# A mixture-of-experts encoder step on one core: the last expert step adds its rows in PSUM, the closing norm reads the banks, and the last weights are loaded in smaller transfers

### What does this kernel compute?

```python
def rmsnorm(x, g):
    y = x * lax.rsqrt(jnp.mean(x * x, axis=-1, keepdims=True) + RMS_EPS)
    return y * g
...
    x = x + concat(rmsnorm(o_a), rmsnorm(o_b)) @ w_out
    # top-1 group of 4, then top-2 of its 8 experts; comb holds the weights, zero elsewhere
    for gi in range(N_GROUPS):
        gate, up = jnp.split(jnp.einsum('nd,edf->nef', t, w_gu[gi]), 2, axis=-1)   # t = rmsnorm(x), 1024 -> 2 x 256
        hmid = jax.nn.silu(gate) * up * comb[:, gi, :, None]
        out = out + jnp.einsum('nef,efd->nd', hmid, w_dn[gi])                      # 256 -> 1024
    x = x + out
    return rmsnorm(x, norm_final_g)
```

### What was edited?

In the last step the six 128x512 pieces of `X` are written by products with the identity into six banks (`kept_rows`: four of them ahead of the second half of gate/up, two between the down products), and the six combine products accumulate onto them. ScalarE squares each bank with a sum; VectorE multiplies each bank by the gain into `yo`; after the 1/sqrt, VectorE and ScalarE scale `yo`. The last step's swiglu, transposes and down products are split by j (the two halves of F). The second half of its gate/up loads is 8 transfers of 0.5 MB, and its down loads are 8 of 0.5 MB, j = 0 of all four experts first. The count of overflow rounds is read in step 2, and `X` is completed in SBUF only if there are such rounds.

```diff
+LAST = tuple((half, t) for half in range(2) for t in range(TT))
+        bR = [bT[0], bT[1], bC[0], bC[1], bG[0], bS[0]]
...
# SyncE
+                else:
+                    for h in range(WIDE):
+                        load_up_quarter(n, h, 2, ld_gu[1][h])
+                    for h in range(WIDE):
+                        load_up_quarter(n, h, 3, ld_end)
+                    sp.wait_ge(y_full, n)
+                    for h in range(WIDE):
+                        load_down_half(n, h, 0, ld_dn[h])
+                    for h in range(WIDE):
+                        load_down_half(n, h, 1, ld_dn_end)
...
+            sp.wait_ge(out_done, 1)
+            sp.dma_start(o["y_s"], yo[TT - 1]).then_inc(st_y, 16)
...
# ScalarE
+            def last_step():
+                n = QUADS - 1
+                act.wait_ge(y_full, n)
+                for j in range(FT):
+                    act.wait_ge(ht_full, n + j + 1)
+                    s.activation(hT[:, j, :], bS[0][:, j * P:(j + 1) * P], ACT.Copy).then_inc(ht_evac, 1)
+                act.wait_ge(y_half, n + 1)
+                act.wait_ge(c_full, 2 * TT * n)
+                s.activation(y_rows[:, 0:512], bO[0][:, :], ACT.Copy, scale=w_all[:, n:n + 1]).then_inc(y_evac_a, 1)
...
-            act.wait_ge(y2_done, 1)
-            for t in range(TT):
-                s.activation(yo[t], X[:, t, :], ACT.Square, accum_out=ss[:, t:t + 1]).then_inc(ss3_done, 1)
-            for t in range(TT):
-                act.wait_ge(out_done, t + 1)
-                act.dma_start(o["y_p"][t * P:(t + 1) * P, :] if t < QT else o["y_s"], yo[t]).then_inc(st_y, 16)
+            for i, (half, t) in enumerate(LAST):
+                act.wait_ge(c_full, 2 * TT * (QUADS - 1) + i + 1)
+                s.activation((oT_flat, oB_flat)[half][:, t * 512:(t + 1) * 512], bR[i][:, :], ACT.Square, accum_out=ss[:, half * TT + t:half * TT + t + 1]).then_inc(ss3_done, 1)
+            act.wait_ge(rs3_done, 1)
+            link(s.activation(yo[0], yo[0], ACT.Copy, scale=rs3[:, 0:1]))
+            act.dma_start(o["y_p"][0:P, :], yo[0]).then_inc(st_y, 16)
+            link(s.activation(yo[1][:, 0:512], yo[1][:, 0:512], ACT.Copy, scale=rs3[:, 1:2]))
+            act.wait_ge(out_done, 2)
+            act.dma_start(o["y_p"][P:2 * P, :], yo[1]).then_inc(st_y, 16)
...
# VectorE
+            def swiglu_last():
+                n = QUADS - 1
+                gl, bank = glu[n % 2], bG[0]
+                dve.wait_ge(gexp, n + 1)
+                for j in range(FT):
+                    gate, up = slice(j * P, (j + 1) * P), slice(F + j * P, F + (j + 1) * P)
+                    link(v.tensor_scalar_add(gl[:, gate], gl[:, gate], 1.0))
+                    link(v.reciprocal(gl[:, gate], gl[:, gate]))
+                    link(v.tensor_tensor(gl[:, gate], gl[:, gate], bank[:, gate], ALU.mult))
+                    if j == 0:
+                        dve.wait_ge(ht_full, n - 1)
+                    v.tensor_tensor(gl[:, up], gl[:, gate], bank[:, up], ALU.mult).then_inc(glu_done, 1)
...
+            def gained(i):
+                half, t = LAST[i]
+                cs = slice(512 * half, 512 * half + 512)
+                dve.wait_ge(ss3_done, i + 1)
+                return v.tensor_tensor(yo[t][:, cs], bR[i][:, :], gbc[:, cs], ALU.mult)
             dve.wait_ge(ld_gain, 32)
-            dve.wait_ge(ss3_done, TT)
+            for i in range(len(LAST) - 1):
+                gained(i)
+            dve.wait_ge(ss3_done, 2 * TT)
+            link(v.tensor_tensor(ss[:, 0:TT], ss[:, 0:TT], ss[:, TT:2 * TT], ALU.add))
             link(v.tensor_scalar(nv[:, 0:TT], ss[:, 0:TT], 1.0 / D, EPS, ALU.mult, ALU.add))
-            inv_sqrt(rs3[:, :], 0, TT)
-            for t in range(TT):
-                v.scalar_tensor_tensor(yo[t], X[:, t, :], rs3[:, t:t + 1], gbc, ALU.mult, ALU.mult).then_inc(out_done, 1)
+            inv_sqrt(rs3[:, :], 0, TT, rs3_done)
+            link(gained(len(LAST) - 1))
+            dve.wait_ge(rs3_done, 1)
+            v.tensor_scalar(yo[TT - 1], yo[TT - 1], rs3[:, TT - 1:TT], None, ALU.mult).then_inc(out_done, 1)
+            v.tensor_scalar(yo[1][:, 512:D], yo[1][:, 512:D], rs3[:, 1:2], None, ALU.mult).then_inc(out_done, 1)
...
# TensorE
+            def kept_rows(i):
+                half, t = LAST[i]
+                mm(bR[i][:, :], ident[:, :], X[:, t, 512 * half:512 * half + 512], True, False)
...
             def gate_up(n):
...
+                    if n == QUADS - 1 and half == 1:
+                        pe.wait_ge(c_evac, 2 * TT * n)
+                        for i in range(4):
+                            kept_rows(i)
+                        for h in range(WIDE):
+                            pe.wait_ge(ld_gu[1][h], n * 16 + 16)
                     for k in range(half * HALF_K, (half + 1) * HALF_K):
+                        if n == QUADS - 1 and k == KT - 2:
+                            pe.wait_ge(ld_end, 16 * WIDE)
...
+            def last_step():
+                n = QUADS - 1
+                pe.wait_ge(ht_evac, n)
+                pe.wait_ge(glu_done, n + 1)
+                te.transpose(bS[0][:, 0:P], glu[n % 2][:, F:F + P], ident[:, :]).then_inc(ht_full, 1)
+                pe.wait_ge(ht_evac, n + 1)
+                for h in range(WIDE):
+                    pe.wait_ge(ld_dn[h], n * 16 + 16)
+                pe.wait_ge(y_evac_a, n)
+                down_part(n, 0, 0)
+                pe.wait_ge(glu_done, n + 2)
+                te.transpose(bS[0][:, P:2 * P], glu[n % 2][:, F + P:2 * F], ident[:, :]).then_inc(ht_full, 1)
+                pe.wait_ge(y_evac_d, n)
+                down_part(n, 1, 0)
+                pe.wait_ge(ht_evac, n + 2)
+                kept_rows(4)
+                kept_rows(5)
+                pe.wait_ge(ld_dn_end, 16 * WIDE)
+                down_part(n, 0, 1).then_inc(y_half, 1)
+                down_part(n, 1, 1).then_inc(y_full, 1)
+                pe.wait_ge(turned_done, n + 1)
+                for i, (half, t) in enumerate(LAST):
+                    if t == 0:
+                        pe.wait_ge(*((y_evac_a, n + 1) if half == 0 else (y_evac_d, n + 1)))
+                    mm(bR[i][:, :], pickT[:, t * P:(t + 1) * P], y_rows[:, half * 512:(half + 1) * 512], False, True).then_inc(c_full, 1)
```

More of the change, by code:

```diff
@@ L409, in build @@
         ss3_done = sem("ss3_done")
-        y2_done = sem("y2_done")
+        rs3_done = sem("rs3_done")
+        ov_back = sem("ov_back")
+        ld_end = sem("ld_end")
+        ld_dn_end = sem("ld_dn_end")
         out_done = sem("out_done")
@@ L528, in load_up, with load_up_quarter, load_down_half @@
                 sp.dma_start(gu_ring[:, h, ks], w_gu[n * WIDE + h][:, ks]).then_inc(ld_gu[half][h], 16)
+            def load_up_quarter(n, h, quarter, done):
+                ks = slice(quarter * 2 * 2 * F, (quarter + 1) * 2 * 2 * F)
+                sp.dma_start(gu_ring[:, h, ks], w_gu[n * WIDE + h][:, ks]).then_inc(done, 16)
+            def load_down_half(n, h, j, done):
+                sp.dma_start(dn_ring[:, h, j * D:(j + 1) * D], w_dn[n * WIDE + h][:, j, :]).then_inc(done, 16)
             def load_down(n, h):
@@ L579, in _ @@
                 sp.wait_ge(gu_full, n)
[L580 to L584, removed]
+                if n < QUADS - 1:
+                    for h in range(WIDE):
+                        load_up(n, h, 1)
+                    sp.wait_ge(y_full, n)
+                    for h in range(WIDE):
+                        load_down(n, h)
+                else:
[3 more added lines that the diff above has]
+                        load_up_quarter(n, h, 3, ld_end)
+                    sp.wait_ge(y_full, n)
+                    for h in range(WIDE):
+                        load_down_half(n, h, 0, ld_dn[h])
+                    for h in range(WIDE):
+                        load_down_half(n, h, 1, ld_dn_end)
             sp.wait_ge(ovr_regs, 1)
@@ L901, in step @@
             def step(n):
-                if n + 1 < QUADS:
-                    rows_evac(n + 1)
+                rows_evac(n + 1)
                 act.wait_ge(ht_full, n + 1)
@@ L929, in step @@
                         s.activation(sp_hT[rows, :, :], src, ACT.Copy).then_inc(sp_ht_evac, 1)
-                if n + 1 < QUADS:
-                    gate_exp(n + 1)
+                gate_exp(n + 1)
+            def last_step():
[7 more added lines that the diff above has]
+                s.activation(y_rows[:, 0:512], bO[0][:, :], ACT.Copy, scale=w_all[:, n:n + 1]).then_inc(y_evac_a, 1)
             rows_evac(0)
@@ L938, in _ @@
             ins.then_inc(keys_done, 1)
-            for n in range(QUADS):
+            for n in range(QUADS - 1):
                 step(n)
-            act.wait_ge(ovr_regs, 1)
-            n_ov = act.value_load(ov_regs[0:1, 2 * OVROWS:2 * OVROWS + 1], min_val=0, max_val=MAXOV)
+                if n == 2:
+                    act.wait_ge(ovr_regs, 1)
+                    n_ov = act.value_load(ov_regs[0:1, 2 * OVROWS:2 * OVROWS + 1], min_val=0, max_val=MAXOV)
```

(92 more changed lines are left out.)

### What does the profiler show before the change?

One profiled execution on the slowest core, in us unless ns is written; L12 is line 12 of the kernel. 1 busy time (PEld: TensorE's weight loads), 2 busy tenths in 40 slices (PEclk: granted clock), 3 DMA queues, 4 the chain that ended last, 5 costly groups with the idle time before them and its releaser, 6 DMA issues.

```text
span 513.0 us, 6914 instructions
## 1 busy us (share of the span) xinstructions
PE 451.7 (88%) x2687; PEld 252.4 (49%) x2687; DVE 196.0 (38%) x599; ACT 99.0 (19%) x239; POOL 18.0 (4%) x49
## 2 busy tenths in 40 slices
PE   4999999999999999999598999999978999498480
PEld 4556545555666755555566457354525344152120
DVE  1300001245452644646755342344443325023234
ACT  4022302253322323321101101010200101010002
POOL 6000011000000001000000000000000000000000
PEclk9799999999999989999688998799998999889885
DMA  8998643200009413004569999999999999999803
GB/s 296 356 388 212 247 165 114 91 1 0 0 18 359 179 50 119 22 0 165 205 245 394 385 396 425 369 401 413 418 418 413 421 411 422 416 417 420 346 1 123
DMA packets 38248, 131.34 MB, mean 256 GB/s; under 512 B 10354, under 2 KB 10406, under 8 KB 30024
## 3 DMA queue, kind: packets, MB, share of 16 engines
q1 hardware_dynamic: 36928, 127.13, 64.0%
q10 hardware_dynamic: 680, 2.15, 1.1%
q0 software_dynamic: 608, 1.62, 0.8%
HBM read 127.69 MB, written 3.19 MB: 255 GB/s over the span
## 4 chain that ended last, share of the span: by engine, by line
PE 69%; DMA 20%; DVE 4%; issue 2%; ACT 2%; SPq 1%; DVEq 0%; ACTq 0%
PE bank L1461 67%; DMA gu_ring<-in_w_expert_gate_up 14%; DMA dn_ring<-in_w_expert_down 4%; DMA gu_ring<-in_w_in 2%; PE bank L1581 1%; PE bank L1687 1%; SPq L528 1%; ACT r_xT L963 1%; DVE r_xT L1453 0%; ACT gu_ring L780 0%; SPq L531 0%; DVE BT L1263 0%; DVE r_kT L1286 0%; PE bank L1657 0%; DVE BT L1260 0%
## 5 line engine op out<-in xcount | busy, mean ns | idle before, releaser
L1461 PE MATMUL bank<-gu_ring,r_xT 128*32 128x512 f32 (+1 forms) x560 | 84.0, 639 | 15.9 <-DMA gu_ring<-in_w_expert_gate_up 15.9
L1461 PE MATMUL bank<-r_xT,gu_ring 128*128 128x384 f32 x192 | 66.2, 504 | 2.2 <-DMA gu_ring<-in_w_in 2.2
L1461 PEld LDWEIGHTS bank<-gu_ring,r_xT 128*32 128x32 f32 (+1 forms) x560 | 26.6, 124 | 70.4 <-issue 70.1
L1461 PE MATMUL bank<-BT,r_qz 128*128 128x128 f32 x384 | 48.2, 289 | 4.5 <-DVE BT L1263 4.5
L1461 PEld LDWEIGHTS bank<-BT,r_qz 128*128 128x128 f32 x384 | 46.7, 204 | 9.9 <-issue 7.4
L1461 PEld LDWEIGHTS bank<-r_xT,gu_ring 128*128 128x128 f32 x192 | 37.5, 197 | 28.1 <-DMA gu_ring<-in_w_in 2.4
L1461 PE MATMUL bank<-r_xs 128*128 128x512 f32 x96 | 49.6, 645 | 0.0
L1461 PE MATMUL bank<-r_xT,dn_ring 128*128 128x384 f32 x128 | 42.6, 486 | 0.0
L1346 DVE TENSOR_TENSOR X<-X,bank 128x512 f32<-128x512 f32 x48 | 33.0, 687 | 23.3 <-PE bank L1461 22.8
L1461 PE MATMUL bank<-dn_ring,V 128*32 128x512 f32 x256 | 30.4, 618 | 6.7 <-ACT V L909 4.6
L1461 PEld LDWEIGHTS bank<-r_xT,dn_ring 128*128 128x128 f32 x128 | 24.0, 190 | 15.0
(11 more groups left out here) (295 smaller groups left out, 460.9 us busy)
## 6 DMA issues: line engine op xcount, KB each, us to landing
gu_ring<-in_w_expert_gate_up SPq DMA_DIRECT2D x64, 1024.0 KB, 16.5
dn_ring<-in_w_expert_down SPq DMA_DIRECT2D x32, 1024.0 KB, 17.4
gu_ring<-in_w_in SPq DMA_DIRECT2D x4, 2048.0 KB, 11.9
dn_ring<-in_w_in SPq DMA_DIRECT2D x2, 2048.0 KB, 19.2
gu_ring<-in_w_out SPq DMA_DIRECT2D x2, 2048.0 KB, 9.8
r_xs<-in_cache_k SPq DMA_DIRECT2D x8, 256.0 KB, 6.8
r_xs<-in_cache_v SPq DMA_DIRECT2D x8, 256.0 KB, 6.9
X<-in_x SPq DMA_DIRECT2D x3, 512.0 KB, 4.3
```

What stands on the lines that cost most here:

```text
L1461: return te.matmul(out, lhsT, rhs, start=start, stop=stop, **kw)
```

### What were the times without the change?

| | us |
|---|---|
| median of 3 runs | 518.34 |
| lowest and highest run | 515.62, 518.96 |
| the profiled execution: its own time | 515.05 |
| the profiled execution: span of the trace | 513.0 |
| busy PE / VectorE / ScalarE | 451.7 / 196.0 / 99.0 |
| 478 to 487: PE busy, GB/s of the DMA engines | 4.17, 335 |
| 487 to 498: PE busy, GB/s | 10.75, 1 |
| 498 to 513: PE busy, VectorE busy, ScalarE busy, GB/s | 0.00, 6.31, 3.23, 105 |

### What was predicted before the run?

TensorE waits for w_down, landing fixed at 486.8 us, so only the 26.2 us to the span's end at 513.0 can change; 2 + 0.7 + 4.4 + 0.3 = 7.4 us, from 518.3 to 510.9, range 508 to 513.6 us.

### Did it help?

Faster: a run takes 1.4% less time than it did.

The changed kernel takes 509.02 us, the median of 4 runs (506.85 to 510.64), against 517.14 us for the kernel before (515.62 to 518.96, one run more than the table above has). The ratio is 0.9855 with a 95% interval of 0.9815 to 0.9895: 7.5 us less, between 5.4 and 9.6 (1 less the ratio, times 517.14). The two medians themselves differ by 8.1 us; in later runs the kernel before had a median of 515.56 us (25 runs) and 515.93 us (13 runs). The profiled executions took 515.05 and 508.93 us; their spans are 513.0 and 506.8 us, a difference of 6.2.

The account below looks back on a forecast made before the run.

Parts of the forecast that it names:

- 2 us from the last down products: Between the last w_down landing and the combine: half of the last down product moves ahead of the landing; 2 us counted of 3.
- 0.7 from the combine: Combine in the last step: 12 passes of about 0.43 us without waits for VectorE, 5.1 us against 5.87; 0.7 us gained.
- 4.4 from the way to the statistics: Last combine product to statistics: add, register reads and three squares (5.6 us) become one square and a small add; 4.4 gained.
- 0.3 from the scaling: Scaling shared with ScalarE: 3.7 us to the last store's issue become about 2.4; 0.3 counted of 1.3, stores still carrying 1.5 MB.
- half of the last down product takes 1.8 to 2.5 us behind the landing: After the last w_down transfer lands: 4.96 us of down product at the low clock become 1.8 to 2.5.
- TensorE would be busy until about 488: Ahead of the last down products: smaller pieces and two late identity products may keep TensorE busy, so 2 us gained of 3.
- fixed at 486.8: Last step: the last transfer of w_down lands at 486.8 us and, with the bytes unchanged, stays there.
- the work moved into waits: Last step: work moved into steps with waits for weights costs nothing there.
- The way to end slower: Last step: sixteen smaller transfers land weights 5 us later, half-clock products add 7 us, about 523 us; chance of slower 0.02.

### Why was the prediction right, and which of its terms were off?

The forecast was 7.4 us less, to 510.9; measured were 7.5 us less (5.4 to 9.6), at 509.02. The path was right: most of the gain lies between the last combine product and the statistics of the closing norm, and the main cause is that the squares no longer wait for all rows. The forecast summed four terms: 2 us from the last down products, 0.7 from the combine, 4.4 from the way to the statistics and 0.3 from the scaling. In the traces they are 1.3, 0.5, 4.7 and 0.1 us, together 6.6; the last step of the changed kernel started 0.4 us later, and the spans differ by 6.2. That the time came out within 0.1 us of the forecast is therefore partly luck. What the runs show:

**The squares no longer wait for all rows: 3.0 us, the main cause of the gain.** Before, three squares of 1024 columns (3.23 us) stood between the last add and the statistics. Now ScalarE squares each 512-column piece while TensorE makes the next, and one square of 0.70 us is left. In the kernel before, squares taken piece by piece in SBUF together with early register reads cut the way from the last product to the statistics from 5.64 to 1.78 us; the reads alone cut it to 4.73; so the rest is 2.95 us, with all rows still added by VectorE. Of this 2.3 us are the squares themselves. The other 0.6 us are a wait that went with them: ScalarE started its first square only when VectorE had passed the branch on the overflow rounds, 0.67 us behind the last add, and now follows an add within 0.03 us. In the changed kernel, making the squares wait for the last product gave back 3.0 us of span behind the combine and took the time from a ratio of 0.9855 to 0.9922. That run leaves the branch as it is and delays VectorE's products with the gain instead, so the two figures share their main part but are not the same sum.

**The register reads: 0.9 us.** With them alone moved to step 2 the stretch behind the last product went from 5.64 to 4.73 us, and the time did not change measurably (ratio 1.0008, 0.9972 to 1.0044). The forecast had the squares, the reads and the last add together as 4.4 us; they came to 4.7 (5.64 less 0.95).

**The adds gone from the end: 0.8 us, and the combine 0.5 us shorter.** With the rows in PSUM the last 0.69 us add and its hand-over are out of the chain: 1.78 us with squares by pieces in SBUF, 0.95 in the changed kernel. The 12 combine passes took 5.39 us in place of 5.87; the forecast said 5.1 and 0.7 gained. TensorE no longer waits for VectorE there (passes follow at 0.43 us). So PSUM accumulation, the part of the change that looks largest, brings 1.3 us behind the first combine product.

**The last down products: 1.3 us, where the forecast had 2.** Its step that half of the last down product takes 1.8 to 2.5 us behind the landing held (1.92, at the full clock). The 4.96 us that it took for the low clock before were a mixture: the granted clock was 0.50 until 489 and 1.00 from 490. Its step that TensorE would be busy until about 488 was short: it was busy until 489.04. The weights, which the forecast took as fixed at 486.8, land at about 487.4 (an estimate: 469.27 plus the 18.1 us that the last weights took from the step's first product in the two kernels with the split in which TensorE waited for them). The difference is the two late identity products: 1.98 us that the PSUM addition put ahead of the last down products. Without them (a kernel that leaves `X` out of these two pieces of the output) the distance from the step's first product to the combine fell from 21.74 to 20.18 us, the same 20.18 that the split of loads and down products alone has, against 23.01 before. So one half of the change took back 1.6 of the 2.8 us that the other half gave. What PSUM addition brings behind the first combine product (1.3 us) is no more than what it costs ahead of it (1.6). An estimate for the change without it, with the split and with squares by pieces in SBUF, is 20.18 + 5.87 + 1.78 + 9.57 = 37.4 us from the step's first product to the end (9.57 is what the kernel before takes from the statistics on), where the changed kernel takes 37.5. No run has this combination, so it is not shown.

**The split matters, and with it the clock.** With loads and down products whole, but the rest of the change in place, the distance from the step's first product to the combine was 24.05 us, longer than in the kernel before. The two late identity products then ran at the granted clock of 0.50 (1.2 GHz) after an idle stretch of 3.5 us, 3.78 us for four passes, and ended after the weights had landed. The forecast counted the work moved into waits as free. That holds only as long as it ends before the wait does, at the clock that TensorE has after idling; for the two products at the end it did not. The four identity products between the gate/up halves took 3.70 us, filled the wait of 4.21 us before, and left the clock at full: the second gate/up half took 3.64 us where it took 4.97. By itself this gained nothing: the split alone, without these four, has the same 20.18 us.

**The scaling on two engines: 0.1 us.** The forecast had 2.4 us from the 1/sqrt to the issue of the last store, 1.3 less than before, and that held (2.35). It counted only 0.3 of the 1.3, as the stores come closer together, and this direction was right. What the traces show is simpler: the three stores carry 1.5 MB, the DMA engines are full for about 3.9 us, and the span ends 5.7 us after the first store is issued, whether the last follows 2.4 us later (before) or 1.2 (after). The first store came 1.32 us after the 1/sqrt before and 1.18 after. A page of the Trainium skill bears on the scaling itself: VectorE: DVE Perf Modes, "The perf-mode tier table", has a float32 `tensor_scalar` in SBUF at twice the rate of a `tensor_tensor`. The trace points the same way: 0.75 us for 1024 columns against 1.28 for the fused form before, which reads two tensors (1.7 times; a plain `tensor_tensor` of this size was not measured). It bought nothing, since the last store is not what the end waits for.

**The way to end slower did not come.** Sixteen small transfers in place of eight were to make the last weights land 5 us later; with the split alone they landed 0.3 us later than before. The Trainium skill, DMA: Bandwidth & Descriptors, section "Bandwidth", advises transfers of at least 1 MiB for 75% of the peak. This case shows no such loss: with the last step's transfers of 0.5 MB in flight the engines moved 405 GB/s (472 to 476 us), with transfers of 1 MB 411 in the same stretch. In both, further transfers were already queued; whether that is the reason was not tested.

What stays open: the times give 7.5 us and the two traces 6.2. The interval of the times covers both, and no run separates the rest. Much of the spread goes with the clock: in the later runs of the kernel before, the three with a mean granted clock of 0.926 took 517.9 to 518.8 us and the three with 0.940 or 0.941 took 511.7 to 514.7.

### What carries over to other kernels?

Behind the last large product, take reductions piece by piece as the banks fill, before moving any addition into PSUM: here the first gave 3.0 us. The addition in PSUM gave 1.3 us behind the first combine product and cost 1.6 ahead of it, because two of its products were still running when the data for the next ones had arrived. Work put into a wait is free only if it ends before the data arrive, and after an idle stretch it may run at half clock, as here (3.78 us in place of 1.98). When the outputs leave at the full rate of the DMA engines without a gap, as in every trace here, the end hangs on the first store, and bringing only the last one forward gains nothing.

### What did the runs show that had not been expected?

- The end of the span is 5.6 to 5.7 us behind the first store in all eight traces: 5.68 before, 5.69 after, 5.7 with the registers read early (507.10 to 512.8), 5.65 with the squares late (504.65 to 510.3), with the last store issued between 1.2 and 2.4 us behind the first.
- The four passes of two identity products took 1.98 us at the granted clock of 1.00 and 3.78 at 0.50.
- A square of a 128x512 bank with its sum takes 0.60 us and the reading of the sum 0.19, together 0.70 as they overlap; six back to back came every 0.57 us: the reading of one overlaps the next.
- Reading one register on VectorE ahead of a branch cost 0.9 us where it stood on the chain, and passing the branch 0.6 more.
